# An expert's collected rows in two banks of 256 columns, each copied and turned by itself

## The chip, the cores and the metric

The kernel runs on one core of a Trainium2 chip. The metric is the device time in microseconds (us); lower is better. Five engines work beside each other: TensorE (PE in the profile, PEld for its weight loads), VectorE (DVE), ScalarE (ACT), GpSimd (POOL) and SyncE (SP), which here only issues transfers. They wait for each other through semaphores. TensorE writes into eight PSUM banks of 128 partitions by 512 single-precision columns; ScalarE and VectorE copy from there to the on-chip memory.

## The reference

Two sequences of 256 tokens and width 1024 pass through two layers. The first layer mixes tokens by two recurrent groups, the second by windowed attention; both end in a mixture of 32 experts, of which each token takes two. All values are single precision. What matters here is the expert part:

```python
def expert_block(args):
    toks, e = args
    xb = x_pad[toks]
    hb = jax.nn.silu(xb @ w_gate[e]) * (xb @ w_up[e])
    return hb @ w_down[e]
```

Each expert has 2 MB of gate, 2 MB of up and 2 MB of down weights in each layer. The rows that an expert returns are weighted and added to the tokens.

## The kernel before

The program is written out by hand for each engine, with semaphores between them; each engine runs its own instructions strictly in the order in which they are written. In `pe_moe`, `act_moe`, `dve_moe` and `sp_moe` the helper `pairs` writes the first and the last pair of experts out, and puts the 14 pairs between into a loop on the engine. So a pass of the loop is two experts (`par` 0 and 1), and a layer has 32.

An expert has room for 64 tokens (`CAP`). All 512 tokens lie in `xm` as four tiles of 128 by 1024. VectorE makes a 0/1 matrix of tokens by places (`build`, line 548). On TensorE the order of an expert `e` is:

1. Gate and up products (line 727), 16 matmuls of 512 columns, after the wait for the tokens `xg` (line 722) and for the two weight slots (lines 723 and 724). Gate goes to the lower and up to the upper 64 partitions of a bank, so two matmuls run side by side.
2. `gather(e + 1)` (lines 694 to 703): the next expert's rows are collected by products of the 0/1 matrix with `xm`, four token tiles by two column halves of 512, into `bank[2]`; column half 0 in its lower 64 partitions, half 1 in its upper. Ahead of the last token tile it waits for `hb_ready` of this expert (line 699), which the turns behind it need.
3. Four turns of the hidden rows `hb` (line 736) into `bank[4 + par]`.
4. `turn_tokens(e + 1)` (lines 705 to 710): after the wait for the copy of the collected rows, four turns of 128 by 128 into `bank[3]`.
5. The down product (line 753), after the wait for the turned hidden rows (line 748) and for the down weights.

A matmul of single precision appears as two records in the trace, and so does its weight load; a turn is one record.

ScalarE's order for an expert is: the silu of the gate (line 479), then `tokens(e + 1)` (lines 468 to 471), which copies `bank[2]` to `xt` in one instruction, then the copy of the turned hidden rows (line 483), then the copy of the expert's output (line 491) and two transfers of it to memory (line 496). VectorE multiplies silu and up (line 620), builds the 0/1 matrix of the expert after next, and scales the turned tokens into `xg` (line 553).

SyncE loads the weights (line 457) into six slots of 2 MB, so two experts' weights are held. The gate and up slots of an expert are loaded anew when its gate and up products are done, the down slot when its down product is done (line 454). Behind the last expert of a layer, blocks for experts with more than 64 tokens follow, if there are any.

Of the kernel before, what the change touches and what calls it, by code (L numbers as in the profile page):

```python
# [17 lines left out]
ACT = mybir.ActivationFunctionType  # L18
AX = mybir.AxisListType

P = 128
# [5 lines left out]
TT = T // P  # L27
# [12 lines left out]
EXPERTS = 32  # L40
# [3 lines left out]
CAP = 64  # L44
# [13 lines left out]
def trunk(nc, a, y_prompt, y_sample):  # L58
    ctx = ExitStack()
    with ctx:  # L60
# [304 lines left out]
        xt = hT[:, 0, :]  # L365
        onehot, at = carve(AR, at, [2, TT, CAP])
# [63 lines left out]
        def ge(eng, s, v):  # L430

            if not (isinstance(v, int) and v <= 0):
                eng.wait_ge(s, v)
# [27 lines left out]
        def act_moe(act, l):  # L461
# [6 lines left out]
            def tokens(e):  # L468
                act.wait_ge(m["xt_raw"], EXPERTS * l + e + 1)
                ge(act, m["xg_raw"], EXPERTS * l + e)  # L470
                nc.scalar.activation(xt, bank[2][:, :], ACT.Copy).then_inc(m["xt_ready"], 1)  # L471
# [3 lines left out]
            def pair(i, last):  # L475
                for par in range(2):
# [6 lines left out]
                    nc.scalar.activation(hT2[:, par, :, :], bank[4 + par][:, 0:256].rearrange("p (c s) -> p c s", c=4),  # L483
# [196 lines left out]
        def pe_moe(pe, l):  # L680
# [13 lines left out]
            def gather(e, par):  # L694
                pe.wait_ge(m["onehot_ready"], EXPERTS * l + e + 1)
                ge(pe, m["xt_ready"], EXPERTS * l + e)
                for t in range(TT):
                    if t == TT - 1:
                        ge(pe, m["hb_ready"], EXPERTS * l + e)
                    for h in range(2):  # L700
                        mm = nc.tensor.matmul(bank[2][h * CAP:(h + 1) * CAP, :], onehot[:, par, t, :],  # L701
                                              xm[:, t, h * 512:(h + 1) * 512], start=(t == 0), stop=(t == TT - 1))
                mm.then_inc(m["xt_raw"], 1)

            def turn_tokens(e):
                pe.wait_ge(m["xt_ready"], EXPERTS * l + e + 1)
                ge(pe, m["xg_ready"], EXPERTS * l + e)
                for k in range(4):
                    mm = nc.tensor.transpose(bank[3][:, k * P:(k + 1) * P], xt[:, k * P:(k + 1) * P], ident[:, :])  # L709
                mm.then_inc(m["xg_raw"], 1)  # L710
# [4 lines left out]
            def pair(i, last):  # L715
                for par in range(2):
# [18 lines left out]
                    for f in range(4):  # L735
                        mm = nc.tensor.transpose(bank[4 + par][:, f * CAP:(f + 1) * CAP], hb[0:CAP, par, f * P:(f + 1) * P],
                                                 ident[0:CAP, 0:CAP])
# [1627 lines left out]
```

## Time and profile before

| | |
|---|---|
| Time, median of 3 runs | 1862.13 us (1859.53 to 1864.28) |
| Span of the profiled execution | 1873.7 us; the profile gives no other time of this execution |
| TensorE busy | 1776.7 us, 95% |
| VectorE, ScalarE, GpSimd busy | 665.1 us (35%), 457.4 us (24%), 74.4 us (4%) |
| Mean granted TensorE clock | 0.973 |
| Moved by DMA | 460.95 MB, mean 246 GB/s |

Busy shares are of the whole span. A group of instructions is told with its line, its engine, what it writes and reads, its shape, the number of runs, the busy time and the mean of one, and behind the bar the time for which the engine sat idle just before it and what ended that. In the table by stretches a row has the stretch and its length, the busy us and instructions of PE, PEld, DVE, ACT and POOL, and then the granted clock, the DMA share and the GB/s. Queue rows (SPq, ACTq) are the issues of transfers, not the transfers. The end of a matmul is modelled, and a group's duration runs to the modelled end of its last member, so groups that follow each other without a stop overlap a little.

### The profile page before, as it was taken

The page shows a single profiled execution, that of the slowest core. Times are in us where ns is not written, and L with a number is a line of the kernel's source. Part 1 is how long each engine was busy: PE and PEld are TensorE (multiplying, and loading weights), DVE is VectorE, ACT ScalarE, POOL GpSimd, SP SyncE. Part 2 cuts the span into 40 slices and gives each one's busy share as a digit, 9 for nine tenths or more (in the row PEclk, how much of TensorE's full clock was granted, in tenths as well). Part 3 has the DMA queues.
Part 4 walks back from the last instruction along what each step waited for, and adds up shares of the span by engine and source line. Part 5 has one row for each costly group of instructions (what it writes and reads, how often), then busy time and mean ns, then how long its engine had stood idle before and what let it go on. Part 6 is the DMA issues. An engine that isn't in the chain of part 4 may idle for free.

```text
span 1873.7 us, 22602 instructions
## 1 busy us (share of the span) xinstructions
PE 1776.7 (95%) x8974; PEld 860.5 (46%) x8974; DVE 665.1 (35%) x1258; ACT 457.4 (24%) x947; POOL 74.4 (4%) x110
## 2 busy tenths in 40 slices
PE   6999899999898999999999989889989999999997
PEld 3434478888553333333333344676533333333332
DVE  3159698886324111111111245681331111111114
ACT  3275323333411111111111132471111111111111
POOL 4130000000000000000000200000000000000002
PEclk9999899999998999999999989897999999999999
DMA  9000000010234999999999872100259999999997
GB/s 303 5 0 1 1 1 2 2 46 2 100 170 185 401 428 430 426 430 428 429 429 430 353 278 90 45 1 1 90 218 416 430 428 430 428 429 428 429 430 268
DMA packets 68230, 460.95 MB, mean 246 GB/s; under 512 B 18700, under 2 KB 19846, under 8 KB 43590
## 3 DMA queue, kind: packets, MB, share of 16 engines
q1 hardware_dynamic: 56118, 435.90, 56.1%
q10 hardware_dynamic: 9744, 15.77, 2.2%
q0 software_dynamic: 2304, 8.39, 1.4%
q8 instruction: 44, 0.72, 0.2%
q14 instruction: 20, 0.16, 0.0%
HBM read 442.21 MB, written 17.83 MB: 246 GB/s over the span
## 4 chain that ended last, share of the span: by engine, by line
PE 85%; DVE 6%; ACT 5%; issue 2%; POOL 1%; DMA 1%; DVEq 0%; ACTq 0%; POOLq 0%
PE bank L727 22%; PE bank L753 12%; PE bank L701 11%; PE bank L2009 6%; PE bank L950 4%; PE bank L1027 3%; PE bank L2315 3%; PE bank L709 2%; PE bank L2152 2%; PE bank L2161 2%; ACT hT L471 2%; PE bank L2143 1%; PE bank L1013 1%; PE bank L1992 1%; PE bank L2062 1%
## 5 line engine op out<-in xcount | busy, mean ns | idle before, releaser
L727 PE MATMUL bank<-ring,arena 128*64 128x512 f32 x2048 | 450.4, 592 | 1.6 <-DVE arena L553 1.6
L620 DVE TENSOR_TENSOR arena<-arena,bank 64x512 f32<-64x512 f32 x64 | 68.3, 1067 | 625.3 <-ACT arena L479 625.1
L727 PEld LDWEIGHTS bank<-ring,arena 128*64 128x64 f32 x2048 | 146.8, 137 | 293.4 <-issue 291.3
L701 PE MATMUL bank<-arena 128*64 128x512 f32 x1024 | 231.6, 593 | 7.4 <-DVE arena L620 4.9
L753 PE MATMUL bank<-ring,arena 128*64 128x512 f32 x1024 | 237.4, 606 | 0.9 <-ACT arena L483 0.9
L2009 PE MATMUL bank<-hT,ring 128*128 128x512 f32 x336 | 149.9, 606 | 6.7 <-ACT arena L1439 4.0
L701 PEld LDWEIGHTS bank<-arena 128*64 128x64 f32 x1024 | 73.5, 137 | 153.0 <-issue 129.2
L479 ACT ACTIVATE arena<-bank 64x512 f32<-64x512 f32 x64 | 37.9, 592 | 401.1 <-PE bank L727 401.1
L753 PEld LDWEIGHTS bank<-ring,arena 128*64 128x64 f32 x1024 | 68.6, 138 | 124.2 <-issue 123.0
L553 DVE TENSOR_TENSOR arena<-bank,gffn 128x512 f32<-128x512 f32 x64 | 44.3, 692 | 184.6 <-PE bank L709 184.6
L2009 PEld LDWEIGHTS bank<-hT,ring 128*128 128x128 f32 x336 | 65.1, 195 | 90.1 <-issue 90.1
L491 ACT ACTIVATE arena<-bank 128x512 f32<-128x512 f32 x64 | 38.2, 597 | 262.8 <-PE bank L753 262.8
L471 ACT ACTIVATE hT<-bank 128x512 f32<-128x512 f32 x64 | 38.2, 597 | 195.9 <-PE bank L701 195.9
L950 PE MATMUL bank<-hT,ring 128*128 128x512 f32 x160 | 73.0, 612 | 1.3 <-issue 1.3
L661 POOL DMA_INDIRECT xn<-expert_rows,dest x16 | 19.8, 1239 | 1338.6 <-DMA expert_rows<-arena 1329.9
L709 PE MATMUL bank<-ident,hT 128*128 128x128 f32 x256 | 42.5, 289 | 20.4 <-ACT hT L471 19.5
L1027 PE MATMUL bank<-ring,hT 128*128 128x512 f32 x128 | 59.1, 619 | 1.2 <-ACT hT L1073 1.2
L2315 PE MATMUL bank<-ring,xn 128*128 128x512 f32 x128 | 57.3, 601 | 0.0
L950 PEld LDWEIGHTS bank<-hT,ring 128*128 128x128 f32 x160 | 31.4, 197 | 41.2 <-issue 41.2
L2152 PE MATMUL bank<-ring 128*128 128x128 f32 x384 | 48.6, 280 | 0.8 <-ACT ring L1517 0.8
L1094 DVE RECIPROCAL arena<-arena 128x512 f32<-128x512 f32 x10 | 33.5, 3352 | 44.2 <-ACT arena L1080 44.1
L2161 PE MATMUL bank<-ring,Zb 128*128 128x128 f32 x384 | 48.1, 278 | 0.0
(371 smaller groups left out, 1919.7 us busy)
## 6 DMA issues: line engine op xcount, KB each, us to landing
ring<-in_moe_w_gate_dram SPq DMA_DIRECT2D x64, 2048.0 KB, 10.0
ring<-in_moe_w_up_dram SPq DMA_DIRECT2D x64, 2048.0 KB, 14.6
ring<-in_moe_w_down_dram SPq DMA_DIRECT2D x64, 2048.0 KB, 12.2
expert_rows<-arena ACTq DMA_DIRECT2D x120, 128.0 KB, 8.3
ring<-in_rec_w_in_dram SPq DMA_DIRECT2D x5, 2048.0 KB, 15.3
ring<-in_att_w_in_dram SPq DMA_DIRECT2D x3, 2048.0 KB, 7.9
ring<-in_rec_w_out_dram SPq DMA_DIRECT2D x2, 2048.0 KB, 8.7
ring<-in_att_w_out_dram SPq DMA_DIRECT2D x2, 2048.0 KB, 20.1
```

The costliest lines, as they stand in the source:

```text
L471: nc.scalar.activation(xt, bank[2][:, :], ACT.Copy).then_inc(m["xt_ready"], 1)
L620: nc.vector.tensor_tensor(hb[0:CAP, par, :].rearrange("s (f p) -> s p f", f=4), sg[0:CAP, par, :].rearrange("s (p f) -> s p f", f=4), bank ...
L701: mm = nc.tensor.matmul(bank[2][h * CAP:(h + 1) * CAP, :], onehot[:, par, t, :], xm[:, t, h * 512:(h + 1) * 512], start=(t == 0), stop=(t ...
L709: mm = nc.tensor.transpose(bank[3][:, k * P:(k + 1) * P], xt[:, k * P:(k + 1) * P], ident[:, :])
L727: mm = nc.tensor.matmul(bank[par][k * CAP:(k + 1) * CAP, :], xg[:, par, c, :], W[k][:, c * FF:(c + 1) * FF], start=(c == 0), stop=(c == KC ...
L753: mm = nc.tensor.matmul(bank[6 + par][h * CAP:(h + 1) * CAP, :], hT2[:, par, f, :], W[2][:, f * D + h * 512:f * D + (h + 1) * 512], start= ...
L950: mm = nc.tensor.matmul(bank[2 + i % 4][:, :], W[:, c, (i % 4) * P:(i % 4 + 1) * P], hT[:, c, :], start=(c == 0), stop=(c == KC - 1))
L1027: mm = nc.tensor.matmul(bank[4 + i % 4][:, :], hT[:, c, t * P:(t + 1) * P], W[:, c, :], start=(c == 0), stop=(c == KC - 1))
L2009: mm = nc.tensor.matmul(o, W[:, c, (f % 4) * P:(f % 4 + 1) * P], hT[:, c, :], start=(c == 0), stop=(c == KC - 1))
L2152: mm = nc.tensor.matmul(bank[q][:, i * P:(i + 1) * P], Mb[u % 2][:, p, 0, :], Tb[u % 2][:, p, 0, :], start=True, stop=True)
L2161: mm = nc.tensor.matmul(bank[2 + q][:, i * P:(i + 1) * P], Zb[:, p, :], Tb[u % 2][:, p, 1, :], start=True, stop=True)
L2315: mm = nc.tensor.matmul(bank[4 + i % 4][:, :], mixT[:, c, (i // 2) * P:(i // 2 + 1) * P], W[i % 2][:, c, :], start=(c == 0), stop=(c == KC ...
```

## The change

The rows of an expert are collected in two groups of 256 columns for each half, `q` 0 into `bank[2]` and `q` 1 into `bank[5]`, with all four token tiles of a group in a row. Each group raises `xt_raw` by itself; ScalarE copies each by itself into its half of `xt`, and the turns wait for the first half ahead of turns 0 and 1, and for the second ahead of turns 2 and 3. The counts of `xt_raw` and `xt_ready` go up by two for each expert. The wait for `hb_ready` stands ahead of the last token tile of the second group. As `bank[5]` now holds collected rows, the hidden rows of both parities are turned into `bank[4]`.

```diff
             def tokens(e):
-                act.wait_ge(m["xt_raw"], EXPERTS * l + e + 1)
-                ge(act, m["xg_raw"], EXPERTS * l + e)
-                nc.scalar.activation(xt, bank[2][:, :], ACT.Copy).then_inc(m["xt_ready"], 1)
+                for q in range(2):
+                    act.wait_ge(m["xt_raw"], 2 * (EXPERTS * l + e) + q + 1)
+                    if q == 0:
+                        ge(act, m["xg_raw"], EXPERTS * l + e)
+                    nc.scalar.activation(xt[:, q * 256:(q + 1) * 256], bank[2 + 3 * q][:, 0:256], ACT.Copy
+                                         ).then_inc(m["xt_ready"], 1)
...
-                    nc.scalar.activation(hT2[:, par, :, :], bank[4 + par][:, 0:256].rearrange("p (c s) -> p c s", c=4),
+                    nc.scalar.activation(hT2[:, par, :, :], bank[4][:, 0:256].rearrange("p (c s) -> p c s", c=4),
...
             def gather(e, par):
                 pe.wait_ge(m["onehot_ready"], EXPERTS * l + e + 1)
-                ge(pe, m["xt_ready"], EXPERTS * l + e)
-                for t in range(TT):
-                    if t == TT - 1:
-                        ge(pe, m["hb_ready"], EXPERTS * l + e)
-                    for h in range(2):
-                        mm = nc.tensor.matmul(bank[2][h * CAP:(h + 1) * CAP, :], onehot[:, par, t, :],
-                                              xm[:, t, h * 512:(h + 1) * 512], start=(t == 0), stop=(t == TT - 1))
-                mm.then_inc(m["xt_raw"], 1)
+                ge(pe, m["xt_ready"], 2 * (EXPERTS * l + e))
+                for q in range(2):
+                    for t in range(TT):
+                        if q and t == TT - 1:
+                            ge(pe, m["hb_ready"], EXPERTS * l + e)
+                        for h in range(2):
+                            lo = h * 512 + q * 256
+                            mm = nc.tensor.matmul(bank[2 + 3 * q][h * CAP:(h + 1) * CAP, 0:256], onehot[:, par, t, :],
+                                                  xm[:, t, lo:lo + 256], start=(t == 0), stop=(t == TT - 1))
+                    mm.then_inc(m["xt_raw"], 1)
 
             def turn_tokens(e):
-                pe.wait_ge(m["xt_ready"], EXPERTS * l + e + 1)
                 ge(pe, m["xg_ready"], EXPERTS * l + e)
                 for k in range(4):
+                    if k % 2 == 0:
+                        pe.wait_ge(m["xt_ready"], 2 * (EXPERTS * l + e) + k // 2 + 1)
                     mm = nc.tensor.transpose(bank[3][:, k * P:(k + 1) * P], xt[:, k * P:(k + 1) * P], ident[:, :])
                 mm.then_inc(m["xg_raw"], 1)
...
-                        mm = nc.tensor.transpose(bank[4 + par][:, f * CAP:(f + 1) * CAP], hb[0:CAP, par, f * P:(f + 1) * P],
+                        mm = nc.tensor.transpose(bank[4][:, f * CAP:(f + 1) * CAP], hb[0:CAP, par, f * P:(f + 1) * P],
```

## Rows read from the trace of the kernel before

**Rows 1.** Busy time by stretch, inside the expert loops of the two layers.

```profile
660.00:1000.00 340.00, 332.93 (x1610) 117.20 (x1608) 45.94 (x69) 46.50 (x91) 0.00 (x0) 1.00 1.01 429
1440.00:1790.00 350.00, 342.93 (x1656) 120.61 (x1654) 46.32 (x69) 47.41 (x92) 0.00 (x0) 1.00 1.01 429
```

**Rows 2.** Groups by line: busy us, mean ns; idle us before, and releasers.

```profile
L727 PE MATMUL bank<-ring,arena 128*64 128x512 f32 x2048 | 450.4, 592 | 1.6 <-DVE arena L553 1.6
...
L709 PE MATMUL bank<-ident,hT 128*128 128x128 f32 x256 | 42.5, 289 | 20.4 <-ACT hT L471 19.5 <-issue 0.7
```

**Rows 3.** The page's chain that ended last, by line.

```profile
PE bank L727 22%; PE bank L753 12%; PE bank L701 11%; PE bank L2009 6%; PE bank L950 4%; PE bank L1027 3%; PE bank L2315 3%; PE bank L709 2%; PE bank L2152 2%; PE bank L2161 2%; ACT hT L471 2%; PE bank L2143 1%; PE bank L1013 1%; PE bank L1992 1%; PE bank L2062 1%
```

**Rows 4.** Timeline of one expert: start us, us, group, idle before and releaser.

```profile
1009.93 3.60 PE L701 MATMUL bank<-arena 128*64 128x512 f32 x16
...
1013.47 0.46 PE L736 MATMUL bank<-ident,arena 64*128 64x64 f32 x4
1013.58 0.60 ACT L471 ACTIVATE hT<-bank 128x512 f32<-128x512 f32 x1 [2.84 <-PE bank L701]
1014.08 0.38 ACT L483 ACTIVATE arena<-bank 128x256 f32<-128x256 f32 x1
...
1014.23 0.66 PE L709 MATMUL bank<-ident,hT 128*128 128x128 f32 x4 [0.31 <-ACT hT L471]
...
1014.82 3.65 PE L753 MATMUL bank<-ring,arena 128*64 128x512 f32 x16
```

**Rows 5.** Timeline: 256-column matmuls, pairs of 128 columns, and the gather's weight loads.

```profile
1176.95 3.62 PE L960 MATMUL bank<-ring,hT 128*128 128x256 f32 x16
...
1181.26 10.52 PE L960 MATMUL bank<-ring,hT 128*128 128x256 f32 x48
...
269.30 0.39 PE L2092 MATMUL bank<-ring,arena 128*64 128x128 f32 x4
269.52 0.39 PE L2095 MATMUL bank<-ring,arena 128*64 128x128 f32 x4
...
1010.36 0.14 PEld L701 LDWEIGHTS bank<-arena 128*64 128x64 f32 x2 [0.29 <-issue]
```

**Rows 6.** Timeline of SyncE's queue: issues of four weight loads.

```profile
614.11 0.33 SPq L457 DMA_DIRECT2D ring<-in_moe_w_gate_dram  x1
...
629.79 0.38 SPq L457 DMA_DIRECT2D ring<-in_moe_w_up_dram  x1
...
1025.77 0.45 SPq L457 DMA_DIRECT2D ring<-in_moe_w_up_dram  x1
...
1806.96 0.42 SPq L457 DMA_DIRECT2D ring<-in_moe_w_up_dram  x1
```

**Rows 7.** Transfers by line for those four issues, same order; last number: us to landing.

```profile
ring<-in_moe_w_gate_dram SPq DMA_DIRECT2D x1, 2048.0 KB, 7.9
...
ring<-in_moe_w_up_dram SPq DMA_DIRECT2D x1, 2048.0 KB, 14.1
...
ring<-in_moe_w_up_dram SPq DMA_DIRECT2D x1, 2048.0 KB, 15.8
...
ring<-in_moe_w_up_dram SPq DMA_DIRECT2D x1, 2048.0 KB, 15.5
```

**Rows 8.** Timeline: the products that use those three up loads.

```profile
652.60 7.04 PE L727 MATMUL bank<-ring,arena 128*64 128x512 f32 x32
...
1048.78 7.04 PE L727 MATMUL bank<-ring,arena 128*64 128x512 f32 x32
...
1829.96 7.04 PE L727 MATMUL bank<-ring,arena 128*64 128x512 f32 x32
```

**Rows 9.** DMA queues from 700 to 1000 us (first two), and the page's instruction queue.

```profile
q1 hardware_dynamic: 8474, 123.42, 96.3%
q10 hardware_dynamic: 3200, 5.25, 4.6%
...
q8 instruction: 44, 0.72, 0.2%
```

## The prediction, made before the change was run

> **What bounds the kernel now.** I read the table by stretches first [rows 1]. In the two expert loops TensorE is busy 97.9% and 98.0% of the time at a granted clock of 1.00 (the 2.4 GHz level), and the DMA engines show a share of 1.01 at 429 GB/s. Two resources are full, and the question is which one sets the pace. The groups by line answer it for the profiled run [rows 2]: the matmuls of line 727, the ones that wait for the gate and up weights, sat idle 1.6 us in all, and that was put down to VectorE, not to a load. The turns of line 709 sat idle 20.4 us, 19.5 of it until ScalarE's copy of line 471. So the weights are in time, and the only stall that comes back for each expert is that of the turns behind the copy. The chain that ended last agrees [rows 3]: beside TensorE's lines stands the copy of line 471 with 2%, which is 37 us of the span and about its 64 runs of 0.60 us.
>
> The timeline of one expert shows the place [rows 4]. One expert takes 15.24 us (from 652.60 to 1048.78 it is 26 of them [rows 8]). The gather starts at 1009.93 and its modelled end is 1009.93 + 3.60 = 1013.53. The copy runs from 1013.58 to 1014.18. Under it TensorE turns the hidden rows (line 736, 1013.47 to 1013.93), then sits idle 0.31 us, turns the tokens (line 709, from 1014.23) and starts the down product at 1014.82. ScalarE is idle for 2.84 us ahead of the copy.
>
> **The change part by part.** *The gather.* 16 matmul records of 512 columns become 32 of 256. Now two of them run side by side, one pair each (3.60 - 0.59)/7 = 0.43 us [rows 4] (0.59 is one record of this form, as in [rows 2]), eight pairs 3.44. The nearest row with 256 columns is line 960, records one behind the other, 16 in 3.62 us and 48 in 10.52 [rows 5]: (10.52 - 3.62)/32 = 0.216 each, and 16 pairs make 3.46. The pairs of line 2092 to 2095, 64 weight columns like the gather's, take 0.22 for two of 128 columns, so a pair of 256 would take at most 0.22, and 16 make 3.52. The added weight loads last 0.14 and hide under 0.216. I take +0.02, with ends 0 and +0.08. If a load did not hide, the gather would pay up to 16 x 0.14 = 2.2 us, but no row with this weight width shows that.
>
> *The copies.* Line 483 copies 128x256 out of a bank in 0.38 [rows 4], so one copy of 0.60 becomes two of 0.38. The first runs in ScalarE's 2.84 us of idle time, beside the second half of the gather, and costs nothing; behind it on ScalarE only the second copy is queued. The second starts where the one copy started, +0.02: 1013.60 to 1013.98.
>
> *The turns.* The first two need the first copy alone, and can follow the hidden rows' turns at once. Those end at 1013.93 + 0.02. Where no wait lies between two groups, the next starts 0.06 to 0.07 ahead of the modelled end of the last (line 736 at 1013.47 behind 1013.53, line 753 at 1014.82 behind 1014.89). So they start at 1013.88, the second two at about 1014.1, behind 1013.98 plus the 0.05 that a signal took here, hence without a stop. The four take 0.59 as before, and the down product could start at 1014.47.
>
> *What is late next.* The down product also waits for ScalarE's copy of the turned hidden rows (line 483). Today that copy starts at 1014.08, ahead of the modelled end of the one before it. After the change it waits for the turns of line 736: 1013.95 + 0.05 = 1014.00, ends at 1014.38, and is seen at 1014.43. That is just ahead of 1014.47, so both chains end together, and the gain of an expert is 1014.82 - 1014.47 = 0.35 us. Ends: 0.28 (the turns start behind the full 1013.95) and 0.39 (only line 483 counts). The one bank for the hidden turns in place of two costs nothing: its next use lies behind the copy that TensorE waits for anyway ahead of the down product.
>
> *The sum on TensorE's side.* 31 such places in each layer, 62 x 0.35 = 21.7. The first expert of each layer, whose copy hides under nothing, gains 0.60 - 0.38 and two of the four turns, about 0.4, so 0.8 for both. In all 22.5 us, and a period of 14.89.
>
> *What the loads allow.* Here I do not take the whole sum. The up weights of a middle expert in the first layer are issued at 629.79 and land 14.1 later, at 643.89 [rows 6, 7]; line 727 uses them at 652.60 [rows 8], a room of 8.71. Twenty-six experts later: 1025.77 + 15.8 = 1041.57, used at 1048.78, room 7.21. So one expert's loads take (1041.57 - 643.89)/26 = 15.30 us, TensorE 15.24, and the room shrinks by 0.058 with each. The transfers are the slower of the two already; the layer ends before it matters. With a period of 14.89 the room shrinks by 0.41 per expert. The last gate load of the layer that found little ahead of it is the fourth expert's, issued at 614.11 and landed 7.9 later [rows 6, 7] with the queue just run down; from there on I take it as never empty, as in [rows 1]. It is issued as soon as the second expert's gate and up products are done, 0.4 + 0.35 = 0.75 earlier than now. The whole stream moves by that, and the room is 9.46 at the fifth expert. The gain, 0.4 + 0.35 for each, meets the room near expert 23 of 32. From there on TensorE waits at line 727 for the up weights, and at the last but one it has gained 7.21 + 0.75 = 7.96, with its own last gap 8.3. In the second layer the same loads are issued at 1806.96, land 15.5 later and are used at 1829.96 [rows 6 to 8]: room 7.50, gain 8.25 + 0.35 = 8.6. Sum: 16.9 us of the 22.5. The new waits are of 0.4 us; the idle 0.31 of today left the clock at 1.00, so I give them no cost in clock.
>
> The profiled span is 1873.7 us, 11.6 above the median of 1862.1; I subtract from both: 1856.8 and 1845.
>
> **The rivals.** *The loads run faster without the profiler.* For the whole gain the loads must take at most 15.18 us per expert, so that the room at the last but one is 10.9: 0.7% less than traced. For it: the timed runs are shorter than the profiled one; against: no row shows loads without the profiler. Then 1862.1 - 22.5 = 1839.6. The Trainium skill (DMA: Bandwidth & Descriptors, "Where 436 GB/s comes from") puts the ceiling at 435.2 GB/s. The traced 429 stands 1.4% below it; at the ceiling the loads would take, as an estimate from that page, 15.08, which is this rival.
>
> *The loads run slower, or the turns gain nothing.* If an expert's loads take 15.57 or more (8.71/26 = 0.33 above 15.24), TensorE waits for them now, and only the earlier start of the stream, 2 x 0.75, is left: 1860.6. Against it: the traced room, and the span that is longer than the runs. A stop between the two kinds of turns as long as the 0.31 of today would give the same.
>
> *The loop outgrows what the sequencer keeps.* A pass (two experts) has 288 matmul and load records of TensorE, 352 after. From 700 to 1000 us only q1 and q10 moved anything [rows 9]: the pass is not fetched again today. If 352 no longer stay, each of the 14 passes of a layer fetches at least one block. 44 fetches took 0.2% of 16 engines' span, 60 us, 1.36 each; 28 passes make 38 us at one block, and 38 - 22.5 gives 1878. It decides from the first pass that does not fit; nothing here shows where that is. The Trainium skill (Runtime: NRT & Kernel Launch, "Instruction fetch mechanics") says that a branch to a target outside the held window forces such a fetch, and gives TensorE room for 2048 instructions; by it 352 records stay, and the trace's missing fetches agree with it for 288.
>
> **How the numbers follow.** Forecast 0.54, faster loads 0.28, no gain 0.11, slower 0.07. The measurement tells from no change about 0.3%, 5.6 us. Faster takes the first two, 0.82. The forecast's own range is 1840 to 1850: loads 0.6% slower than traced (15.39) take away 0.09 x 26 = 2.3 us per layer, 4.7, and loads 0.4% faster give back most of the missing 5.6. With the second case's 1839.6 and its upper gain of 0.39 per expert (1837) the range becomes 1837 to 1852.
>
> **What would show it.** Right: the idle before line 709 falls from 20.4 to under 3 us; an expert early in each layer takes 14.85 to 14.95, late ones 15.25 to 15.35, with idle time before line 727 until a load; that idle adds up to about 5 to 6 us. The gather stays within 3.4 to 3.6 us. Wrong: all experts at 14.9 (faster loads), idle time before line 753 until line 483 (that chain was the longer), a new queue of instruction fetches in the loop, or pairs of the gather further apart than 0.24.

## The result, and the profile after

| | before | after |
|---|---|---|
| Time, median | 1862.95 us (1857.91 to 1877.97, 20 runs) | 1856.98 us (20 runs; 1847.36 to 1868.59 but for one at 3054) |
| Span of the profiled execution | 1873.7 us | 1854.8 us (its time 1856.55) |
| TensorE busy | 1776.7 us, 95% | 1771.6 us, 96% |
| Mean granted TensorE clock | 0.973 | 0.978 |

The ratio is 0.9949, with an interval of 0.9929 to 0.9969: 9.5 us faster, between 5.8 and 13.2; the medians alone differ by 6.0. The run at 3054 us, at a mean clock of 0.553, is not in the ratio. The forecast was 1845, a gain of 16.9 us, and the range ended at 1852: the sign was right, the size was not. The 7 us that are missing from 16.9 are the subject of what follows.

**Inside the loops nearly all came as forecast.** The changed kernel's busy time by stretch, the columns as in [rows 1], of an early and a late part of the first layer's loop:

```profile
660.00:880.00 220.00, 220.00 (x1294) 95.29 (x1292) 28.88 (x43) 34.04 (x73) 0.00 (x0) 1.00 1.01 429
900.00:1020.00 120.00, 118.91 (x692) 53.28 (x692) 15.99 (x24) 17.91 (x38) 0.00 (x0) 1.00 1.01 429
```

Early, the profile shows no idle time of TensorE in 220 us; late, 1.1 us in 120. The timeline of one early expert, to be held against [rows 4]:

```profile
701.62 3.63 PE L706 MATMUL bank<-arena 128*64 128x256 f32 x32
...
703.57 0.38 ACT L473 ACTIVATE hT<-bank 128x256 f32<-128x256 f32 x1 [1.14 <-PE bank L706]
...
705.18 0.46 PE L742 MATMUL bank<-ident,arena 64*128 64x64 f32 x4
705.29 0.38 ACT L473 ACTIVATE hT<-bank 128x256 f32<-128x256 f32 x1 [1.34 <-PE bank L706]
...
705.57 0.66 PE L715 MATMUL bank<-ident,hT 128*128 128x128 f32 x4
705.68 0.38 ACT L486 ACTIVATE arena<-bank 128x256 f32<-128x256 f32 x1
...
706.16 3.65 PE L759 MATMUL bank<-ring,arena 128*64 128x512 f32 x16
```

The gather takes 3.63 us instead of 3.60. The first copy lies under it, the second under the turns of the hidden rows (line 742), and the turns of the tokens (line 715) follow without a stop, where 0.31 us was idle. The groups by line say it for the whole run:

```profile
L733 PE MATMUL bank<-ring,arena 128*64 128x512 f32 x2048 | 451.4, 593 | 3.6 <-DMA ring<-in_moe_w_up_dram 1.6 <-DVE arena L556 1.6
...
L715 PE MATMUL bank<-ident,hT 128*128 128x128 f32 x256 | 42.4, 287 | 0.2
...
L742 PE MATMUL bank<-ident,arena 64*128 64x64 f32 x256 | 29.8, 238 | 9.9 <-DVE arena L623 9.9
```

The 20.4 us ahead of the turns [rows 2] are 0.2. The first line has a new releaser, the up loads. The third is the surprise: 9.9 us idle ahead of the turns of the hidden rows, where the line of before (736) had 3.6. It falls at the ends of the two layers, 4.9 us each.

**From expert 23 of 32 on (counted from 0) the loads set the pace in the first layer, from expert 25 on in the second.** First an issue of SyncE and how long it took to land, then TensorE's starts of gate and up products, from the same layer of the changed kernel:

```profile
911.00 0.33 SPq L457 DMA_DIRECT2D ring<-in_moe_w_up_dram  x1
...
ring<-in_moe_w_up_dram SPq DMA_DIRECT2D x1, 2048.0 KB, 22.6
```

```profile
933.64 7.09 PE L733 MATMUL bank<-ring,arena 128*64 128x512 f32 x32
...
949.01 7.09 PE L733 MATMUL bank<-ring,arena 128*64 128x512 f32 x32 [0.27 <-DMA ring<-in_moe_w_up_dram]
...
964.20 7.09 PE L733 MATMUL bank<-ring,arena 128*64 128x512 f32 x32
...
979.59 7.09 PE L733 MATMUL bank<-ring,arena 128*64 128x512 f32 x32 [0.28 <-DMA ring<-in_moe_w_up_dram]
...
1040.73 7.09 PE L733 MATMUL bank<-ring,arena 128*64 128x512 f32 x32 [0.29 <-DMA ring<-in_moe_w_up_dram]
```

The load issued at 911.00 lands at 933.6 and is used at 933.64: the room of 8.71 has been used up. From there an expert takes (1040.73 - 933.64)/7 = 15.30 us, the transfers' own pace, and every second one shows a wait of 0.3 us for its up load. The others are held too, though no wait is shown: their products start 0.06 to 0.08 us behind the modelled end of the down product before (933.64 behind 933.57), where those of an early expert start 0.17 ahead of it (888.40 ahead of 888.57). The profile puts 1.6 us of idle time until an up load down to the matmuls of line 733, and 4.2 to their weight loads, which are loaded beside other matmuls; so the sum of the two, 5.8, is not the loss. In the chain that ended last, line 471's 2% [rows 3] is gone, and 9% stand at a load:

```profile
PE bank L733 19%; PE bank L759 10%; PE bank L706 9%; DMA ring<-in_moe_w_up_dram 9%; PE bank L2015 5%; PE bank L956 4%; PE bank L2321 3%; PE bank L1033 3%; PE bank L2158 2%; PE bank L2167 2%; PE bank L715 2%; PE bank L2149 1%; DMA expert_rows<-arena 1%; PE bank L742 1%; DMA xn<-expert_rows,dest 1%
```

**Behind the loop some of it is given back.** The timeline of the end of the first layer, before:

```profile
1061.07 1.16 POOL L661 DMA_INDIRECT xn<-expert_rows,dest  x1 [562.67 <-DMA expert_rows<-arena]
...
1064.89 7.04 PE L727 MATMUL bank<-ring,arena 128*64 128x512 f32 x32
...
1066.10 1.28 DVE L606 SCALAR_TENSOR_TENSOR X<-xn,arena,X 128x1024 f32<-128x1024 f32 x1 [4.77 <-DMA xn<-expert_rows,dest]
...
1072.66 1.03 DVE L620 TENSOR_TENSOR arena<-arena,bank 64x512 f32<-64x512 f32 x1 [0.43 <-ACT arena L479]
...
1073.75 0.46 PE L736 MATMUL bank<-ident,arena 64*128 64x64 f32 x4 [1.82 <-DVE arena L620]
...
1074.68 3.65 PE L753 MATMUL bank<-ring,arena 128*64 128x512 f32 x16 [0.47 <-ACT arena L483]
```

And after:

```profile
1053.03 1.16 POOL L664 DMA_INDIRECT xn<-expert_rows,dest  x1 [553.25 <-DMA expert_rows<-arena]
...
1056.53 7.04 PE L733 MATMUL bank<-ring,arena 128*64 128x512 f32 x32
...
1062.10 5.29 DVE L609 SCALAR_TENSOR_TENSOR X<-xn,arena,X 128x1024 f32<-128x1024 f32 x4 [9.12 <-DMA xn<-expert_rows,dest]
...
1067.42 1.03 DVE L623 TENSOR_TENSOR arena<-arena,bank 64x512 f32<-64x512 f32 x1
...
1068.50 0.69 PE L742 MATMUL bank<-ident,arena 64*128 64x64 f32 x4 [4.93 <-DVE arena L623]
...
1069.66 5.79 PE L759 MATMUL bank<-ring,arena 128*64 128x512 f32 x16 [0.47 <-ACT arena L486]
```

At the end of a layer GpSimd fetches the experts' returned rows (line 664, eight transfers for each layer), and VectorE adds them to the tokens (line 609). Four of these additions stand ahead of the last expert's product of silu and up (line 623) in VectorE's order. Before, the first row was there 5.03 us after its issue (1066.10 - 1061.07), and the four additions lay under the last gate and up product. Now it is there after 9.07 us; the four additions of 1.3 us run in one go, 1062.10 to 1067.39, and the product of line 623 has to queue behind them. It starts 10.89 us after the last gate and up product began, where it was 7.77. TensorE is idle 4.93 us in place of 1.82, and the down product behind that runs at a granted clock of 0.50, 1.2 GHz (stretch 1068 to 1070, below): 5.79 us for the 3.65 of before.

```profile
1068.00:1070.00 2.00, 1.03 (x6) 0.80 (x8) 1.42 (x2) 0.38 (x1) 1.12 (x2) 0.50 0.90 281
```

Why the rows come late is told by the last down load of the layer, an issue and a landing of before, then of after:

```profile
1048.99 0.33 SPq L457 DMA_DIRECT2D ring<-in_moe_w_down_dram  x1
...
ring<-in_moe_w_down_dram SPq DMA_DIRECT2D x1, 2048.0 KB, 13.0
```

```profile
1040.48 0.33 SPq L457 DMA_DIRECT2D ring<-in_moe_w_down_dram  x1
...
ring<-in_moe_w_down_dram SPq DMA_DIRECT2D x1, 2048.0 KB, 21.1
```

It lands at 1062.0 before, 2.9 us ahead of the last gate and up product, and at 1061.6 after, 5.1 us behind its start. The DMA queues show what the rows meet. SyncE's loads are in q1, the returned rows in q0. After, from 1053 to 1057 us, when the first rows have been asked for, and then from 1057 to 1062:

```profile
q1 hardware_dynamic: 120, 1.70, 100.0%
```

```profile
q0 software_dynamic: 335, 1.24, 61.8%
q1 hardware_dynamic: 62, 0.75, 35.6%
```

In the first 4 us the rows' queue moves nothing, then both share the engines, and the first row is added 0.5 us after the last load has landed. Before, q1 had 9.7% from 1060 to 1064 us, and q0 had 99.5% from 1064 to 1068. A late issue is not the reason: against the last gate and up product GpSimd's first issue stands 3.8 and 3.3 us ahead in the two layers before, and 3.5 and 3.8 after.

The last landing and the last gate and up product can be counted from a matmul ahead of the loop, line 684 before (at 578.79) and 687 after (at 580.20). From there the last product starts 9.8 us earlier (486.10, 476.33), but the weights are all in only 1.8 us earlier (483.2, 481.4). Before, the rows came in while the DMA engines ran dry; that time is gone.

The account by layer, from that first matmul to the start of the last addition to the tokens (line 645 after): 511.51 to 505.45 and 511.11 to 506.91, together 10.3 us. Up to the last gate and up product 9.8 and 7.1 were gained, 16.9; behind it 3.7 and 2.9 went back. The 10.3 fit the timed 9.5, but there is an accident in them: at the first experts each execution has the clock at 0.50 in other places, and e9 below, the same kernel, gains 21.2 up to the last gate and up product by the same count. From the second expert's gate and up products to the last ones the clock is at 1.00 in all these traces, and the count is steadier: 13.2 us gained and 6.6 given back behind them, in e9 14.2 and 7.8. That leaves 6.6 and 6.4; with the 1.5 us that the forecast has ahead of the second expert about 8, within the timed 5.8 to 13.2.

The profiled spans differ by 18.9. Of this, 10.0 us lie between the two layers' expert parts (268.5 us before, 258.5 after), which the change doesn't touch. In the attention part of the second layer, TensorE's clock was at 0.50 for 23.9 us of the profiled execution of before; that of e8, a kin of the changed kernel, has the same (0.50 from 1260 to 1283 us). The stretch from 1260 to 1290 us, before and after:

```profile
1260.00:1290.00 30.00, 25.93 (x102) 20.27 (x101) 4.83 (x14) 8.27 (x24) 0.00 (x0) 0.60 0.00 1
```

```profile
1260.00:1290.00 30.00, 28.22 (x112) 16.85 (x112) 4.31 (x9) 6.13 (x12) 0.00 (x0) 0.97 0.00 1
```

### The profile page after: what moved, and what is told of

It reads as the page before. It is cut to its first block, busy times and chain, and to the rows that moved or that the text cites. A ratio compares the mean times of both kernels' runs of the same rounds, so it can differ in the third digit from the quotient of the medians.

```text
span 1854.8 us, 24854 instructions
## 1 busy us (share of the span) xinstructions
PE 1771.6 (96%) x9998; PEld 942.8 (51%) x9998; DVE 665.5 (36%) x1258; ACT 474.2 (26%) x1011; POOL 71.9 (4%) x110
## 4 chain that ended last, share of the span: by engine, by line
PE 76%; DMA 11%; DVE 7%; ACT 3%; issue 2%; POOL 1%; SPq 0%; ACTq 0%; DVEq 0%; POOLq 0%
PE bank L733 19%; PE bank L759 10%; PE bank L706 9%; DMA ring<-in_moe_w_up_dram 9%; PE bank L2015 5%; PE bank L956 4%; PE bank L2321 3%; PE bank L1033 3%; PE bank L2158 2%; PE bank L2167 2%; PE bank L715 2%; PE bank L2149 1%; DMA expert_rows<-arena 1%; PE bank L742 1%; DMA xn<-expert_rows,dest 1%
## 5 line engine op out<-in xcount | busy, mean ns | idle before, releaser
L733 PEld LDWEIGHTS bank<-ring,arena 128*64 128x64 f32 x2048 | 153.2, 137 | 292.5 <-issue 286.0
L706 PE MATMUL bank<-arena 128*64 128x256 f32 x2048 | 234.6, 381 | 6.6 <-DVE arena L623 4.0
L706 PEld LDWEIGHTS bank<-arena 128*64 128x64 f32 x2048 | 156.7, 138 | 99.2 <-issue 37.1
L759 PEld LDWEIGHTS bank<-ring,arena 128*64 128x64 f32 x1024 | 70.8, 139 | 127.2 <-issue 122.9
L473 ACT ACTIVATE hT<-bank 128x256 f32<-128x256 f32 x128 | 49.0, 383 | 173.2 <-PE bank L706 173.2
L664 POOL DMA_INDIRECT xn<-expert_rows,dest x16 | 17.4, 1090 | 1320.0 <-DMA expert_rows<-arena 1304.3
L2167 PEld LDWEIGHTS bank<-ring,Zb 128*128 128x128 f32 x384 | 45.4, 192 | 5.9 <-issue 4.9
## 6 DMA issues: line engine op xcount, KB each, us to landing
ring<-in_moe_w_gate_dram SPq DMA_DIRECT2D x64, 2048.0 KB, 15.2
```

Source lines behind the costliest of these rows:

```text
L473: nc.scalar.activation(xt[:, q * 256:(q + 1) * 256], bank[2 + 3 * q][:, 0:256], ACT.Copy).then_inc(m["xt_ready"], 1)
L706: mm = nc.tensor.matmul(bank[2 + 3 * q][h * CAP:(h + 1) * CAP, 0:256], onehot[:, par, t, :], xm[:, t, lo:lo + 256], start=(t == 0), stop=( ...
L733: mm = nc.tensor.matmul(bank[par][k * CAP:(k + 1) * CAP, :], xg[:, par, c, :], W[k][:, c * FF:(c + 1) * FF], start=(c == 0), stop=(c == KC ...
L759: mm = nc.tensor.matmul(bank[6 + par][h * CAP:(h + 1) * CAP, :], hT2[:, par, f, :], W[2][:, f * D + h * 512:f * D + (h + 1) * 512], start= ...
L2167: mm = nc.tensor.matmul(bank[2 + q][:, i * P:(i + 1) * P], Zb[:, p, :], Tb[u % 2][:, p, 1, :], start=True, stop=True)
```

## The experiments

Theory 1, from the two traces: the loop gains what was forecast until the loads bind, and the rows that come back at the layer's end now wait behind the loads. Rivals: that the loads are not what holds the loop (0.35 us per expert isn't there), or that TensorE's late start behind the product of line 623 is the loss, whatever the loads do.

The table puts the runs beside each other: the ratio to the kernel before with its interval, and from the traces an early expert's period in layer 0, and for layer 0 / layer 1 the start of the first and of the last row addition and of the last down product, counted from the start of the last gate and up product (all us).

| | median | ratio | period | first row added | down product | last row added |
|---|---|---|---|---|---|---|
| before | 1862.95 | 1 | 15.24 | 1.2 / 1.1 | 9.8 / 9.8 | 14.6 / 15.2 |
| after | 1856.98 | 0.9949 (0.9929 to 0.9969) | 14.88 | 5.6 / 5.6 | 13.1 / 13.1 | 18.3 / 18.0 |
| e1 | 1863.26 | 0.9975 (0.9943 to 1.0007) | 15.24 | -1.9 / -2.1 | 9.8 / 9.8 | 12.6 / 12.6 |
| e2 | 1842.27 | 0.9861 (0.9806 to 0.9917) | 14.88 | -1.1 / -2.4 | 9.8 / 9.8 | 12.6 / 12.6 |
| e3 | 1855.12 | 0.9926 (0.9889 to 0.9963) | 14.88 | 5.8 / 6.4 | 10.5 / 11.1 | 20.8 / 19.4 |
| e4 | 1849.08 | 0.9899 (0.9859 to 0.9939) | 14.88 | 7.3 / 7.4 | 12.1 / 12.3 | 17.4 / 17.5 |
| e5 | 1843.15 | 0.9895 (0.9848 to 0.9943) | 14.88 | 0.0 / -0.2 | 9.8 / 9.8 | 12.9 / 12.9 |
| e6 | 1854.41 | 0.9958 (0.9928 to 0.9987) | 15.08 | 4.1 / 3.1 | 11.4 / 10.4 | 16.5 / 15.4 |
| e7 | 1856.76 | 0.9954 (0.9922 to 0.9985) | 15.04 | 4.9 / 5.0 | 12.5 / 12.6 | 16.8 / 17.7 |
| e8 | 1855.27 | 0.9950 (0.9925 to 0.9974) | 14.88 | 1.2 / 0.6 | 15.2 / 14.8 | 18.3 / 18.8 |
| e9 | 1853.22 | 0.9956 (0.9927 to 0.9986) | 14.88 | 6.1 / 6.7 | 13.6 / 14.3 | 18.8 / 18.7 |
| e10 | 1848.20 | 0.9898 (0.9862 to 0.9934) | 14.88 | 6.8 / 7.8 | 11.7 / 12.6 | 16.9 / 17.9 |
| e11 | 1856.57 | 0.9941 (0.9915 to 0.9967) | 14.88 | 3.1 / 2.4 | 14.2 / 13.6 | 18.4 / 17.8 |

### e1 and e2: half of the down weights, before and after

The same edit in the kernel before (e1) and in the changed one (e2):

```diff
-                        sp.dma_start(slot[s].rearrange("p (c f) -> p c f", c=c), src).then_inc(slot_loaded[s], 16)
+                        w = 2 if k == 2 else c
+                        sp.dma_start(slot[s].rearrange("p (c f) -> p c f", c=c)[:, 0:w, :], src[:, 0:w, :]
+                                     ).then_inc(slot_loaded[s], 16)
```

> The kernel before with half of each expert's down weights left out of the load (1 MB in place of 2; the products run on whatever the other half of the slot holds, so this time is of less work). An expert then moves 5.5 MB, 12.8 us at the 429 GB/s of [rows 1], below TensorE's 15.24. All theories: TensorE's 0.31 us stall stays and sets the period, 15.24; time within 4 us of the kernel before (1858 to 1864), as the loads were never waited for.

> The changed kernel with the same half of the down weights left out of the load. Theory 1 (the loads take the gain: from expert 23 on directly, and behind the loop because the returned rows queue behind them): no wait at the gate and up products, 14.9 us in every expert, first returned row about 5 us after its issue as before the change; 22 us faster than e1, so 1837 to 1842. Theory 2 (TensorE's clock or the gather takes it): 6 to 10 us faster than e1, 1851 to 1855.

With a sixth of the weights away the kernel before stays where it was (1863.26), and the changed one falls to 1842.27, just outside what was expected: 21.0 us between the two, where 22.5 was the sum on TensorE's side. With ten and four runs this 21 is good to some 12 us either way, going by the two intervals; from the second expert to the last, e2's trace is 18.7 us shorter than that of before (447.74 and 449.55 for 458.01 each), where the steps give 21. The group of the gate and up products in e2 no longer has a load among its releasers:

```profile
L735 PE MATMUL bank<-ring,arena 128*64 128x512 f32 x2048 | 450.6, 592 | 1.6 <-DVE arena L558 1.6
```

So most of TensorE's gain is there once the loads are out of the way, and in the changed kernel they take 5.5 us of it between the second expert and the last (18.7 against 13.2). The end of the layer is back too: the last down product starts after 9.8 us in e1 and e2 alike.

### e3: the last product of silu and up ahead of two of the row additions

```diff
                     if last and not par:
                         add_rows(0)
-                        add_rows(1)
...
             pairs(dve, pair)
+            add_rows(1)
             add_rows(2)
```

> The changed kernel, with VectorE's last silu product put behind two of the returned rows in place of four. Theory 1 (the end of a layer is set by the landing of the returned rows, late behind the loads): TensorE's idle time ahead of the last hidden turns falls from 4.9 to about 2.3 us, but the layer ends at most 1.3 us earlier; time 1853 to 1857. Rival (VectorE's order alone costs the 3.35 us between the last gate/up and down products in each layer): 6 to 7 us faster than the changed kernel, 1850.

The down product starts 2.0 to 2.7 us earlier than after the change, and the time hardly moves (1855.12). The last row is added later than before the edit, 20.8 and 19.4 us. The two additions that now stand behind the product free their row buffers later, and later rows wait for those buffers. So TensorE's late start alone is not the loss; in e3 the rows end the layer. That speaks against the second rival.

### e4: eight buffers for the rows

Four of the eight transfers wait for a buffer, that is for an addition. Here the other four go into weight slot 4, free once the gate and up products of the last expert but one are done; with e3's order.

```diff
+            def row_buffer(n):
+                return rows[:, n, :] if n < 4 else slot[4][:, (n - 4) * D:(n - 3) * D]
...
-                    dve.wait_ge(rows_loaded[n % 4], 16 * (2 * l + n // 4 + 1))
-                    nc.vector.scalar_tensor_tensor(X[:, t, :], rows[:, n % 4, :], wtok
+                    dve.wait_ge(rows_loaded[t], 32 * (l + 1))
+                    nc.vector.scalar_tensor_tensor(X[:, t, :], row_buffer(n), wtok
...
-                    if i >= 4:
-                        pool.wait_ge(row_added, 8 * l + i - 3)
+                    if i == 4:
+                        pool.wait_ge(moe[l]["gu_done"], EXPERTS * l + EXPERTS - 1)
```

> The changed kernel with e3's order and eight buffers for the returned rows in place of four (the other four in a weight slot that is free by then), so that all eight row transfers are issued without waiting for VectorE. Theory 1: they land at the DMA engines' rate, the last about 1071.4 in the profiled run's time in place of 1074.9, and a layer ends about 3.5 us earlier: 6 to 8 us faster than the changed kernel, 1848 to 1852. Rival (the clock at the layers' ends is what is lost): no more than 2 us faster, 1855.

The time came out within what was expected (1849.08), the trace only in part:

```profile
1066.42 2.61 DVE L612 SCALAR_TENSOR_TENSOR X<-xn,arena,X 128x1024 f32<-128x1024 f32 x2 [11.64 <-DMA xn<-expert_rows,dest]
...
1072.55 5.25 DVE L612 SCALAR_TENSOR_TENSOR X<-ring,arena,X 128x1024 f32<-128x1024 f32 x4
```

The first rows come still later, 11.4 us after their issue; the four last additions then need no wait at all. The layer's end has become VectorE's own row of work, eight additions and the product of silu and up, and beside it TensorE, whose down product takes 6.57 and 6.26 us here: behind the last row VectorE still waits 0.7 and 0.35 us for it. The last row is added only 0.6 to 0.9 us earlier than after the change.

### e5: the last expert's up and down loads cut

```diff
-                        sp.dma_start(slot[s].rearrange("p (c f) -> p c f", c=c), src).then_inc(slot_loaded[s], 16)
+                        w = 16 if last and par and k else D if k == 2 else FF
+                        sp.dma_start(slot[s].rearrange("p (c f) -> p c f", c=c)[:, :, 0:w], src[:, :, 0:w]
+                                     ).then_inc(slot_loaded[s], 16)
```

> The changed kernel, with the up and down loads of the last expert of each layer cut to 16 columns (its products run on old data; 4 MB in each layer are left out, all other loads stay). So the loop is bound as before, and only what lies ahead of the returned rows in the DMA engines is gone. Theory 1 (the backlog delays the returned rows, and these hold VectorE and TensorE): the first row lands about 5 us after its issue in place of 9.1, the last silu product comes 7.8 us after the last gate and up products begin in place of 10.9, and the kernel is 6 to 8 us faster than the changed one, 1849 to 1851. Rival (order on VectorE or the clock, whatever the transfers do): 10.9 stays, 1855 to 1857.

```profile
1051.70 1.16 POOL L666 DMA_INDIRECT xn<-expert_rows,dest  x1 [551.89 <-DMA expert_rows<-arena]
...
1056.16 7.04 PE L735 MATMUL bank<-ring,arena 128*64 128x512 f32 x32
...
1056.20 1.28 DVE L611 SCALAR_TENSOR_TENSOR X<-xn,arena,X 128x1024 f32<-128x1024 f32 x1 [3.60 <-DMA xn<-expert_rows,dest]
...
1063.94 1.03 DVE L625 TENSOR_TENSOR arena<-arena,bank 64x512 f32<-64x512 f32 x1 [1.22 <-ACT arena L484]
...
1065.02 0.46 PE L744 MATMUL bank<-ident,arena 64*128 64x64 f32 x4 [1.82 <-DVE arena L625]
```

The loop is that of the changed kernel, waits for the up loads included (a late expert takes 15.30). But with the 4 MB gone that used to be in flight at the end, the first row is there 4.50 us after its issue, the product of line 625 follows ScalarE, and TensorE waits the 1.82 us of before. From the start of the last gate and up products to the end of the layer it takes 26.0 and 23.5 us, as before the change (26.1 and 24.5; after it 29.8 and 27.4). That shows the cause: the loss at the end of the layer is the rows' wait behind the loads. It isn't the clock: that fell to 0.50 under the last down product here too, which took 5.35 us in both layers. The median, 1843.15, is further down than expected and within 2 us of what the prediction gave to the change; but three of the four executions have a mean clock of 0.982, where the two such executions of the changed kernel took 1847.4 and 1847.5. So the size is better taken from the trace.

### e6: two copies, the gather undivided

The kernel before, in which only the copy is made in two and the turns wait for each.

```diff
-                nc.scalar.activation(xt, bank[2][:, :], ACT.Copy).then_inc(m["xt_ready"], 1)
+                for q in range(2):
+                    nc.scalar.activation(xt[:, q * 256:(q + 1) * 256], bank[2][:, q * 256:(q + 1) * 256], ACT.Copy
+                                         ).then_inc(m["xt_ready"], 1)
```

> The kernel before, gather undivided in one bank, with the copy alone cut into two of 256 columns and the turns waiting for each. First copy to 1013.96, second started in its shadow at 1013.86 to 1014.24 in the time of [rows 4]: the third turn at 1014.29, the down product at 1014.6, gain 0.2 per expert, period 15.0. Theory 1: the room shrinks by 0.25 and lasts to the end, the backlog is nearly as deep, the layers' ends lose 2 to 3 us: 8 us faster than before, 1852 to 1858, as good as the whole change. Rival (what counts is TensorE's gain per expert): 5 us faster, 1858.

A period of 15.08, and the loads no longer bind (0.16 us less for each expert doesn't use up the room). From the second expert to the last the two layers gain 8.4 us (453.28 and 454.37 for 458.01 each), the changed kernel's 13.2, and less of it goes back at the end, 3.0 us for 6.6. In the time no difference can be told (1854.41, ratio 0.9958 against 0.9949, each good to 0.002 to 0.003): in these runs the undivided gather with two copies can't be told from the whole change.

### e7: the first turn waits for both copies

```diff
+                pe.wait_ge(m["xt_ready"], 2 * (EXPERTS * l + e) + 2)
                 ge(pe, m["xg_ready"], EXPERTS * l + e)
                 for k in range(4):
-                    if k % 2 == 0:
-                        pe.wait_ge(m["xt_ready"], 2 * (EXPERTS * l + e) + k // 2 + 1)
```

> The changed kernel, but the first turn waits for both copies. The second copy ends 0.2 earlier than the one copy did, so the idle time ahead of the turns falls from 0.31 to about 0.1 and an expert gains 0.2, period 15.04, with no wait for loads or hardly any at the end. Theory 1: about 8 us faster than before, 1852 to 1858. If the second bank alone made the gain, the period would be 14.9; if the early first two turns made all of it, 15.2.

```profile
L714 PE MATMUL bank<-ident,hT 128*128 128x128 f32 x256 | 41.9, 286 | 7.0 <-ACT hT L473 0.6 <-issue 0.5
...
L732 PE MATMUL bank<-ring,arena 128*64 128x512 f32 x2048 | 450.4, 592 | 1.6 <-DVE arena L556 1.6
```

7.0 us come back ahead of the turns, the period is 15.04 and no load is waited for. The time is that of the change (1856.76). With e6 that makes three kernels with periods of 15.08, 15.04 and 14.88 whose times can't be told apart. The traces say why for the last step: e7 gains 11.6 us from the second expert to the last and gives back 4.5, the changed kernel gains 13.2 to 14.2 (e9) and gives back 6.6 to 7.8. What the loop gains beyond e7 is given back at its end.

### e8: the last down load behind the first returned row

```diff
+                        if last and par and k == 2:
+                            sp.wait_ge(rows_loaded[0], 16 * (2 * l + 1))
```

> The changed kernel, with the last expert's down load of each layer issued only when the first returned row has landed (2 MB less ahead of the rows, nothing left out). Theory 1: the first row lands 5 to 6 us after its issue, the last silu product is back at about 7.8, the down weights land about 1067 in the profiled time, and a layer ends about 5 us earlier than in the changed kernel: 8 to 11 us faster than it, 1846 to 1849. Rival (the rows wait for something else than the loads): no gain, or slower where the down product waits for its weights, 1857 or more.

```profile
1057.97 1.28 DVE L611 SCALAR_TENSOR_TENSOR X<-xn,arena,X 128x1024 f32<-128x1024 f32 x1 [4.81 <-DMA xn<-expert_rows,dest]
1058.02 0.33 SPq L459 DMA_DIRECT2D ring<-in_moe_w_down_dram  x1
...
1068.43 1.28 DVE L611 SCALAR_TENSOR_TENSOR X<-xn,arena,X 128x1024 f32<-128x1024 f32 x1 [5.49 <-DMA xn<-expert_rows,dest]
...
1070.83 0.69 PE L744 MATMUL bank<-ident,arena 64*128 64x64 f32 x4 [6.92 <-DVE arena L625]
```

A miss. The first row came early, 4.62 us after its issue. But the down load that was let go at 1058.02 now shared the DMA engines with the fourth row, whose transfer was issued at 1057.30: the load landed at 1069.1, and the row's addition starts only at 1068.43. The product of silu and up has to queue behind that, and TensorE is idle 6.92 us. The wait has been moved from the first row to the fourth.

### e9, e10 and e11: the change, e4 and a later down load, on one chip

e9 is the changed kernel without an edit, e10 is e4, and e11 is e4 with the last down load held until two rows are there:

```diff
+                        if last and par and k == 2:
+                            sp.wait_ge(rows_loaded[0], 32 * (l + 1))
```

> The changed kernel as it is, beside e10 and e11 on the same chip. Theory 1: 9 to 10 us faster than the kernel before, 1853 to 1857, with 9 us to the first returned row. If it comes out at 1849 or below, what e4 showed was no gain of e4's.

> e4 again, to compare it with the changed kernel on one chip. In e4's trace the rows' last addition still began 21.5 us after the first issue (21.8 in the changed kernel), so by theory 1 it should hardly be faster: 1852 to 1856, within 3 us of e9. By e4's time alone: 5 to 8 us faster than e9.

> e10, and the last expert's down load issued only when the first two returned rows have landed. Theory 1 (each transfer that lies ahead of the rows costs them its time): two additions are done before the last silu product, which comes at 7.8 to 8.5 us in place of 10; the last addition starts at about 19 us in place of 21.5; 5 to 6 us faster than e9, 1848 to 1851. Rival (the down weights then come late and hold the down product as long): as e9 or slower.

e10 is again the fastest with the whole of the work in it (1848.20, ratio 0.9898, 0.9862 to 0.9934). It stands 5 us below e9, where theory 1 had at most 3. The two intervals overlap, and the clock has a part in it: five of e9's twelve executions had a mean clock of 0.972 to 0.974 and none of e10's six; among those at 0.979 and over, 2 to 3 us are left between the two (e9 1848.4 to 1853.4, e10 1845.8 to 1853.0), as in the traces: from the second expert on, e9 keeps 6.4 us and e10 8.3. e11 is a miss:

```profile
1057.47 2.61 DVE L614 SCALAR_TENSOR_TENSOR X<-xn,arena,X 128x1024 f32<-128x1024 f32 x2 [6.63 <-DMA xn<-expert_rows,dest]
...
1062.17 1.03 DVE L628 TENSOR_TENSOR arena<-arena,bank 64x512 f32<-64x512 f32 x1 [2.10 <-ACT arena L484]
...
1068.63 5.77 PE L765 MATMUL bank<-ring,arena 128*64 128x512 f32 x16 [4.91 <-issue]
```

VectorE isn't late any more, but the down product stands idle for 4.91 us. The profile names nothing that ends this wait; the weights that were held back do: issued at 1057.51, they land 11.0 us later, at 1068.5, and the product starts at 1068.63. Neither of the two other orders of the transfers, e8 and e11, helped: the same bytes must pass at the layer's end, and the wait went to what came last.

## Why the prediction was right or wrong, step by step

- **The gather, the copies, the turns: right, but for the second layer's period.** 3.63 us against 3.62, both copies covered, 0.2 us idle ahead of the turns against "under 3". Early experts take 14.88 and 14.91 in the first layer (forecast 14.89), and 14.91 and 15.01 in the second, outside the forecast's 14.85 to 14.95: every other one has 0.1 more between the turns of the tokens and the down product (0.72 us from start to start, 0.62 in the others). Why was not tried.
- **The loads of 15.30 us: right.** From the expert where the room ends, an expert takes 15.30, and the DMA engines still move 429 GB/s, as in [rows 1]. It happened at expert 23 in the first layer, forecast "near expert 23". What the loads take away, by e2 against the changed kernel, is 3.4 and 2.1 us in the two layers, 5.5; the sums of the forecast differ by 22.5 - 16.9 = 5.6. The sign that was named for it, idle time at the gate and up products of "about 5 to 6 us", is 1.6 at the matmuls; it makes 5.8 only with the weight loads.
- **16.9 us up to the last gate and up product: met by luck.** The traces have 9.8 and 7.1. From the second expert to the last, the two layers gained 6.9 and 6.4 (e9: 7.0 and 7.2) where the steps give 7.6 and 7.9. The 2.2 us that were short there came in at the first experts, where a half clock fell differently in the two profiled executions.
- **"Sum: 16.9 us of the 22.5", subtracted whole from span and median: this step failed.** The 16.9 us were carried from the last gate and up product to the end of the run, and the time behind it was given no cost and no reason for having none. "The layer ends before it matters" holds for the gate and up products of the kernel before; for what comes behind them it was not asked. I took the room of 7.2 us as free to be used. It was the time in which the returned rows came in: the DMA engines were through with the weights 2.9 us ahead of the last product. With the room gone, the rows wait behind the loads, VectorE's four additions stand ahead of the last product of silu and up, and 6.6 us (7.8 in e9) go back. e5, which takes away only loads that the rows wait behind, gives nothing back. No part of the sum went over the transfers that share the DMA engines with the loads, though the prediction called these full from its first paragraph. The Trainium skill (DMA: Bandwidth & Descriptors, "Issuing engines are not separate DMA queues") says that transfers run on the same 16 DMA engines and interleave, whichever engine issues them. The traces agree: the first row asked for by GpSimd was there after 9.07 us behind SyncE's loads and after 4.50 without them, and from 1057 to 1062 us both queues move.
- **The rivals.** Faster loads (1839.6, a chance of 0.28) fell: loads at 15.30 us bind in the trace, and e2, for which they don't bind, is 15 us faster than the change. The Trainium skill's ceiling of 435.2 GB/s (DMA: Bandwidth & Descriptors, "Where 436 GB/s comes from"), by which they would take 15.08 as an estimate, isn't reached in either trace. The reason that was given for this rival, timed runs shorter than the profiled one by 11.6 us, is the clock's: timed executions of the kernel before at a mean clock of 0.974, on the chip of e9, took 1874.4 and 1875.4 us, about the profiled 1873.7 at 0.973. No gain from the turns fell with the 0.2 us. The loop that outgrows the sequencer fell too: 45 fetches of instructions against 44 [rows 9].

```profile
q8 instruction: 45, 0.74, 0.2%
```

- **The chances.** "Faster" was right. The range ended at 1852 because every case in it had the end of the layer at no cost; with hindsight, a term of 0 to 8 us there, for transfers behind a full queue, would have brought its end to 1860.

## What to carry to other kernels

Where a stream of loads and an engine are both near full, the room between a load's landing and its use is not free time: follow it to the end of the loop and list every transfer that is issued there, whichever engine issues it. In the first layer here the last products started 9.8 us earlier and the last landing came only 1.8 earlier; of the 9.8 us, 6.1 were left at the layer's end. When that place binds, a smaller gain in the loop (e6, e7) can't be told from a larger one in the time, and taking bytes away (e5) did what the two reorderings (e8, e11) didn't.

## What the runs showed of the chip that was not expected

- Executions of one kernel differ in where TensorE's clock stands at 1.2 GHz. The profiled one of before has 23.9 us of it in the attention part, where that of after has next to none (0.60 against 0.97 from 1260 to 1290 us). The changed kernel's executions took 1847.4 and 1847.5 us at a mean clock of 0.982, 1853.4 to 1856.6 at 0.978, and 1868.6 at 0.971. That is more than the 9.5 us that were to be measured, so a gain of 10 us needs many runs. At 0.980 to 0.982 the two kernels, e9 and the kernel before on its chip, have 1848.4 to 1852.7 and 1859.8 to 1865.0, about 11 us apart by their medians.
- The clock at a layer's end did not follow from the length of the wait there. The down product took 3.65 us behind 1.82 us of idle time in both layers before, but 5.35 behind the same 1.82 in both layers of e5, and in e1 5.31 in one layer and 3.65 in the other. So of the changed kernel's 5.79 behind 4.93 us, 2.1 more than before, no run here shows that the longer wait is the reason.
